# Where three tiles of x return to, and when the decode rows and the closing products run, in a hybrid decoder step

## The chip, the cores and the metric

The kernel runs on one core of one Trainium2 chip. The metric is device time in microseconds (us), the median of three runs. A profiled execution gives a span, the time from its first to its last instruction, and a time of its own that also holds what lies around the span.

## The reference, cut to what matters

One layer of a decoder over 512 prompt tokens and 8 x 4 = 32 sample tokens, at width 1024: RMSNorm, one input projection, two token mixers (sparse attention with three branches, and a gated MLP over chunks), and then the part that the change touches:

```
pa = (o * silu(za)) @ w_pa
pb = (sgu * silu(zb)) @ w_pb
merged = sigmoid(ra) * pa + sigmoid(rb) * pb        # ra, rb: 1024 wide each
x_new  = x + merged @ w_o                           # 1024 x 1024
y      = x_new * rsqrt(mean(x_new**2) + eps) * final_g
```

So the end of the layer needs the gates ra and rb until the products pa and pb have been multiplied by them, the original x again for the residual, and a sum of squares over a whole row of 1024 before any value of y can be written.

## The kernel before, in words

The kernel is written engine by engine: five instruction streams (SP for loads, POOL, ACT, DVE, PE) that walk the same list `ORDER`, built by `plan()` at line 176, and each stream does its share of every entry. What an entry waits for is written out with semaphores. So the place of an entry in `ORDER` sets its place in the stream of every engine that takes part in it; an engine that waits in one entry starts nothing of a later one.

Every float32 product is done as three passes over a high and a low half of each operand ("split" on ACT makes the high half of a weight block, "low" on DVE the low half). Weights come in blocks of 256 columns, called slots, in two halves each, through a ring of three raw buffers. `load_raw` (line 731) issues the load of a half; it belongs to the entry "low" of an earlier half, and it first waits until that half's low part is made and, where the decode rows read the raw half themselves, until those rows are done.

The tokens are four tiles of 128 prompt rows (0 to 3) and the 32 sample rows, called the decode rows (`NT`). The two stages at the end are:

- **Slots P0 to P3** (the products with w_pa and w_pb, eight groups of 12 matmuls each). For each of the eight blocks dt of 128 merged channels, and for both halves hf of the tokens, DVE multiplies the product by the gate in place (line 1605), adds the two (line 1609), ACT makes the high half (line 1177) and DVE the low half (line 1614, entry "mlo", counted by the semaphore `m_lo`, 1 to 16). The gates are the 16 tiles `sig` of 544 columns; those of rb for block dt are used up when "mlo" of that block is done. Those of ra hold the merged values, which the decode rows still read later.
- **Slots WO0 to WO3** (the product with w_o, 256 columns of y each). Each slot has four groups of 24 matmuls, one for each tile of prompt rows, and one of 64 small matmuls for the decode rows (line 1757). The order of the groups is that of `tiles` in `plan()`: WO0 has tile 0, its decode rows, tiles 1 and 2, the decode rows of WO1, tile 3; in WO1 to WO3 the decode rows of the next slot stand ahead of tile 3. Groups alternate between two PSUM banks, so a group can start when DVE has read the group before the last. DVE adds the product to x in place (line 1621), ACT squares the sum and accumulates (line 1007).

For the first add of a tile, x must have been loaded again. Tile 0 and the decode rows are loaded before the P slots (lines 797 to 800). Tiles 1 to 3 go to `xr`, into space where the operands of the P products lie, and their entry "load_x" stands behind the last P group (line 802).

What closes the kernel: "fg" (line 1622) multiplies columns 0 to 767 of a tile by final_g and collects its partial sum of squares, "fs", "fsum" and "fin" of `NT` finish the decode rows (a small product on PE spreads their sums), and "fin" of a tile makes the root (DVE, then ACT's square root, then four small steps on DVE), multiplies and stores: ACT the columns 0 to 511 with its own store (lines 1185 and 1187), DVE columns 768 to 1023 and 512 to 767 (lines 1658 and 1660), whose store SP issues (line 815). In slot WO3, "fin" of a tile stands right behind that tile's product.

Of the kernel before, what the change touches and what calls it, by code (L numbers as in the profile page):

```python
# [165 lines left out]
def rows_of(s):  # L166

    return ("main", s, NT, 0)
# [7 lines left out]
def plan():  # L176
    order, groups = [], []
    for s, (name, kind, _, _) in enumerate(SLOTS):
        if kind in ("tm", "wo"):
            tiles = [("main", s, i, 0) for i in range(NT)]  # L180
            if s == 0:
                a, b = tiles, [("main", 1, i, 0) for i in range(NT)]
                tiles = [a[0], a[1], b[0], b[1], ("main", 0, NT, 0), rows_of(1), a[2], a[3], b[2], rows_of(2), b[3]]
            elif s == 1:
                continue
            else:
                if name == "WO0":
                    tiles.insert(1, rows_of(s))
                if s + 1 < len(SLOTS) and SLOTS[s + 1][1] == kind:
                    tiles.insert(-1, rows_of(s + 1))  # L190
            groups += tiles
        elif kind == "tr":
            groups += [("main", s, a, hf) for a in range(2) for hf in range(2)]
        else:
            groups += [("main", s, a, hf, y) for a in range(2) for hf in range(2) for y in range(2)]
# [146 lines left out]
    while state["n"] < len(groups):  # L342
        s = groups[state["n"]]
        main(1)
        if last:
            order.append(last)
        last = None
        if s[1] == SLOT["WO2"] and not by_rows(s) and s[2]:
            order.append(("fg", s[2] - 1))
        if s == ("main", SLOT["WO2"], NT - 1, 0):  # L350
            order.append(("fs",))
        if len(s) == 5:
            if s[4]:
                last = ("mlo", 2 * (s[1] - SLOT["P0"]) + s[2], s[3])
            if s == ("main", SLOT["P3"], 1, 1, 1):
                order += [last, ("load_x",)]
                last = None
        elif s[1] == SLOT["WO3"] and not by_rows(s):
            order += [("fg", NT - 1), ("fsum",), ("fin", NT)] if s[2] == 0 else []
            order.append(("fin", s[2]))  # L360
    return order, units


# [111 lines left out]
def nsa_gmlp_layer(nc, x_p, x_s, ck_cmp, cv_cmp, ck_sel, cv_sel, ck_win, cv_win, pages, w_in, w1k, w1v, w_sp,  # L475
# [4 lines left out]
    with ctx:  # L480
# [103 lines left out]


        xr_slots = U[:, 0:5120].rearrange("p (i c) -> p i c", i=5)
        xr = [xr_slots[:, (i + 4) % 5, :] for i in range(NT + 1)]

        bank = [ctx.enter_context(nc.psum_tensor(n, [P, 512], F32)) for n in ("m0", "m1", "t0", "t1", "s0", "s1", "s2", "o")]
        M, TB, S, O = bank[0:2], bank[2:4], bank[4:7], bank[7]  # L590
# [138 lines left out]
        @block.sync  # L729
        def _(sp):  # L730
            def load_raw(r):
                s, hf = divmod(r, 2)
                if s >= len(SLOTS):
                    return
                name, kind, c0, w = SLOTS[s]
                if r >= NRAW:
                    sp.wait_ge(lo_done, r - NRAW + 1)
                    g = rows_of((r - NRAW) // 2)
                    if by_rows(g):
                        sp.wait_ge(main_done, MAIN_AT[g] + 1)  # L740
                dst = raw[:, r % NRAW, :, 0:w]
                ks = slice(4 * hf, 4 * hf + 4)
                if name.startswith("ZA"):

                    n = int(name[2])
                    for g in range(G):
                        a = c0 + g * 256 + n * 128
                        sp.dma_start(raw[:, r % NRAW, :, g * 128:g * 128 + 128],
                                     w_dram[:, ks, a:a + 128]).then_inc(raw_loaded[r % NRAW], 16)
                elif kind == "wp" and hf == 0:  # L750

                    for g in range(G):
                        sp.dma_start(raw[64 * g:64 * g + 64, r % NRAW, :, 0:w],
                                     w_pa.rearrange("(g k d) n -> g d k n", g=G, k=J)[g, :, :, c0:c0 + w]).then_inc(raw_loaded[r % NRAW], 16)
                elif kind == "wp":
                    sp.dma_start(dst, w_pb.rearrange("(k p) n -> p k n", p=P)[:, :, c0:c0 + w]).then_inc(raw_loaded[r % NRAW], 16)
                elif kind == "wo":
                    sp.dma_start(dst, wo_dram[:, ks, c0:c0 + w]).then_inc(raw_loaded[r % NRAW], 16)
                else:
                    sp.dma_start(dst, w_dram[:, ks, c0:c0 + w]).then_inc(raw_loaded[r % NRAW], 16)  # L760


            def load_x(i):
                sp.dma_start(x_in[0:n_sp(i), i, :], x_p[tok(i), :] if i < NT else x_s).then_inc(x_loaded[i], 16)

            load_x(0)
            load_raw(0)
            load_raw(1)
            load_x(1)
            load_raw(2)  # L770
            for i in FIRST[2:]:
                load_x(i)
            n_win = 0
            for s in ORDER:
                if s[0] == "low":
                    load_raw(2 * s[1] + s[2] + NRAW)
                elif s[0] == "load_params":
                    sp.dma_start(prm[:, D:N_PARAM], params[:, D:N_PARAM]).then_inc(const_loaded, 16)
                    sp.dma_start(cst[:, P:NC_CONST], consts[:, P:NC_CONST]).then_inc(const_loaded, 16)
                    sp.dma_start(pages_sb[:, :], pages).then_inc(small_loaded, 16)  # L780
                    sp.dma_start(ws_raw, w_sp).then_inc(small_loaded, 16)
                elif s[0] == "load_w1":
                    sp.dma_start(w1_at[0], w1k.rearrange("(j p) n -> p j n", p=P)).then_inc(w1_loaded[0], 16)
                    sp.dma_start(w1_at[1], w1v.rearrange("(j p) n -> p j n", p=P)).then_inc(w1_loaded[1], 16)
                elif s[0] == "xt" and s[2] == 0 and s[1] % 5 in (1, 3):

                    for b in range(2 * n_win, 2 * n_win + 2):
                        sp.dma_start(sk_win[b, 0:512 - TQ, :], ck_win[b, TQ:512, :]).then_inc(win_out, 16)
                        sp.dma_start(sv_win[b, 0:512 - TQ, :], cv_win[b, TQ:512, :]).then_inc(win_out, 16)
                    n_win += 1  # L790
                elif s[0] == "tt":
                    sp.wait_ge(p_turned, s[1] + 1)
                    for n in range(BY_SYNC):
                        sp.dma_start(*block_move(s[1], n)).then_inc(p_moved[s[1] % 4], 16)
                elif s[0] == "oz" and s[1] == NT - 1:

                    sp.wait_ge(p_used, len(UNITS))
                    sp.dma_start(xr[0][:, :], x_p[tok(0), :]).then_inc(xr_loaded[0], 16)
                    for j in range(4):
                        sp.dma_start(x_rows[32 * j:32 * j + 32, :, :], in_quarters(x_s)[:, j, :, :]).then_inc(xr_loaded[NT], 16)  # L800
                    sp.dma_start(pm("final_g"), final_g).then_inc(fg_loaded, 16)
                elif s[0] == "load_x":
                    sp.wait_ge(main_done, MAIN_AT[("main", SLOT["P3"], 1, 1, 1)] + 1)
                    for i in range(1, NT):
                        sp.dma_start(xr[i][:, :], x_p[tok(i), :]).then_inc(xr_loaded[i], 16)
                elif s[0] == "fin":
                    i = s[1]
                    k = FINS.index(i)
                    if i == NT:
                        sp.wait_ge(f_out, k + 1)  # L810
                        for j in range(4):
                            sp.dma_start(in_quarters(y_s)[:, j, :, :], x_rows[32 * j:32 * j + 32, :, :]).then_inc(y_out, 16)
                        continue
                    sp.wait_ge(f_out, k + 1)
                    sp.dma_start(y_p[tok(i), FIN_CUT:D], xr[i][:, FIN_CUT:D]).then_inc(y_out, 16)
            sp.wait_ge(y_out, 16 * (4 + 2 * NT))
            sp.wait_ge(win_out, 16 * 2 * NB)
            sp.wait_ge(out_done, 16 * N_OUT)
            sp.wait_ge(cmp_out, 32)
# [137 lines left out]
        def _(act):  # L957
            for s in ORDER:
# [35 lines left out]
                elif kind == "main" and SLOTS[s[1]][1] != "wp":  # L994
                    name, mk = SLOTS[s[1]][0], SLOTS[s[1]][1]
                    n = MAIN_AT[s]
                    if mk == "wo":
# [6 lines left out]
                        else:  # L1004
                            act.wait_ge(m_lo, 16)
                        x = xr[i][:, 256 * c:256 * c + 256] if i < NT else x_rows[:, c, :]
                        nc.scalar.activation(U[:, 5120:5120 + x.shape[1]], x, ACT.Square,
                                             accum_out=st[:, 20 + 4 * i + c:21 + 4 * i + c]).then_inc(f_ssq, 1)
                        continue
                    act.wait_ge(main_done, n + 1)  # L1010
# [180 lines left out]
        def _(dve):  # L1191
# [24 lines left out]
            for s in ORDER:  # L1216
# [417 lines left out]
                elif kind == "fin":  # L1634
# [15 lines left out]
                    if i == NT:  # L1650
# [2 lines left out]
                            ins = v.scalar_tensor_tensor(x_rows[r, :, :], x_rows[r, :, :], root[r, :], in_quarters(pm("final_g"))[r, j, :, :],  # L1653
                                                         ALU.mult, ALU.mult)
                        ins.then_inc(f_out, 1)
                        continue
                    x = xr[i][:, 768:D]
                    v.scalar_tensor_tensor(x, x, root, pm("final_g")[:, 768:D], ALU.mult, ALU.mult)
                    x = xr[i][:, FIN_CUT:768]
# [391 lines left out]
```

## Time and profile before

| | |
|---|---|
| median of three runs | 603.98 us (603.53 to 605.56) |
| the profiled execution's own time | 604.81 us |
| its span | 603.1 us |
| PE busy | 561.1 us (93%), 5102 matmuls |
| DVE busy | 335.5 us (56%) |
| ACT busy | 266.4 us (44%) |
| POOL busy | 152.7 us (25%) |
| mean granted TensorE clock | 0.977 |

Times inside the execution are counted from the start of the span. Busy shares are means over stages that differ; which wait ended last in a stage is read from the chain of waits and from the timelines of the engines in that stage. In a timeline, a bracket at the end of a row gives the idle time of the engine just before it and what ended it.

### The profile page before, as it was taken

The numbers are of one execution on the slowest core, as the hardware profiler recorded it, in microseconds if no ns is written. First come the engines' busy times: TensorE is split into PE (matmuls) and PEld (weight loads), VectorE is DVE, ScalarE is ACT, GpSimd is POOL, SyncE is SP. The second block draws the span as 40 slices with busy tenths as digits, with TensorE's granted clock in tenths as the row PEclk, the third lists the DMA queues.
The fourth block names the chain that finished last, engine by engine and source line by source line (L and its number), as shares of the span: only waits on it lengthen the run. The fifth ranks groups of instructions, "written<-read, shape, count | busy, mean of one in ns | idle before, by whom it ended". The sixth has DMA issues, their size and how long they took to land.

```text
span 603.1 us, 12786 instructions
## 1 busy us (share of the span) xinstructions
PE 561.1 (93%) x5102; PEld 504.8 (84%) x5102; DVE 335.5 (56%) x826; ACT 266.4 (44%) x601; POOL 152.7 (25%) x273
## 2 busy tenths in 40 slices
PE   6899999999898999998999999999986999998992
PEld 4899999999797998897797876767765999998992
DVE  5632223687957673354365488677760467662375
ACT  5543435436423452432324378677770542321333
POOL 0015333111101132622500036657785000000000
PEclk9999999999969999999999999999996999998998
DMA  9447821462416344662832156655532533206104
GB/s 300 157 115 217 283 82 52 161 242 68 126 32 215 105 123 124 232 226 77 292 92 63 36 139 173 161 148 117 149 100 67 149 89 107 86 6 241 36 2 148
DMA packets 61068, 80.52 MB, mean 134 GB/s; under 512 B 8273, under 2 KB 49745, under 8 KB 60754
## 3 DMA queue, kind: packets, MB, share of 16 engines
q1 hardware_dynamic: 48768, 49.44, 27.3%
q0 software_dynamic: 11520, 29.14, 15.5%
q10 hardware_dynamic: 722, 1.12, 0.5%
q8 instruction: 41, 0.67, 0.4%
q14 instruction: 17, 0.14, 0.1%
HBM read 65.23 MB, written 8.13 MB: 122 GB/s over the span
## 4 chain that ended last, share of the span: by engine, by line
PE 58%; DVE 5%; ACT 2%; issue 2%; POOL 1%; DMA 1%; ACTq 0%; SPq 0%; DVEq 0%
PE m L1673 39%; PE s L1980 4%; PE o L1987 3%; PE t L1882 1%; PE s L1855 1%; POOL U L937 1%; PE s L1856 1%; PE s L1858 1%; PE t L1819 1%; DMA U<-in_x_p 1%; PE o L1941 1%; PE s L1896 1%; DVE w_lo L1254 1%; PE t L1960 1%; PE t L1953 1%
## 5 line engine op out<-in xcount | busy, mean ns | idle before, releaser
L1673 PE MATMUL m<-h_hi,w_hi 128*128 128x272 f32 x448 | 134.6, 301 | 0.5 <-DVE w_lo L1254 0.5
L1673 PE MATMUL m<-h_hi,w_lo 128*128 128x272 f32 x448 | 129.6, 289 | 0.0
L1673 PE MATMUL m<-h_lo,w_hi 128*128 128x272 f32 x448 | 129.4, 289 | 0.0
L1673 PE MATMUL m<-w_hi,h_hi 128*128 128x256 f32 (+2 forms) x360 | 105.3, 292 | 4.4 <-DVE U L1621 2.0
L1673 PE MATMUL m<-w_lo,h_hi 128*128 128x256 f32 (+2 forms) x360 | 102.8, 285 | 0.0
L1673 PE MATMUL m<-w_hi,h_lo 128*128 128x256 f32 (+2 forms) x360 | 102.7, 285 | 0.0
L1254 DVE TENSOR_TENSOR w_lo<-raw,w_hi 128x1024 fp32r<-128x1024 f32 (+2 forms) x62 | 71.2, 1154 | 50.6 <-ACT w_hi L985 50.4
L937 POOL DMA_DIRECT2D U<-p_turn x144 | 75.5, 532 | 88.2 <-DVE p_turn L1584 83.7
L1673 PEld LDWEIGHTS m<-h_hi,w_hi 128*128 128x128 f32 x448 | 84.9, 190 | 11.8 <-issue 10.1
L1673 PEld LDWEIGHTS m<-h_lo,w_hi 128*128 128x128 f32 x448 | 85.2, 190 | 0.0
L1673 PEld LDWEIGHTS m<-h_hi,w_lo 128*128 128x128 f32 x448 | 85.1, 190 | 0.0
L1673 PEld LDWEIGHTS m<-w_hi,h_hi 128*128 128x128 f32 (+1 forms) x360 | 68.6, 191 | 6.2 <-DVE U L1621 2.3
L1673 PEld LDWEIGHTS m<-w_lo,h_hi 128*128 128x128 f32 (+1 forms) x360 | 68.9, 191 | 0.1
L1673 PEld LDWEIGHTS m<-w_hi,h_lo 128*128 128x128 f32 (+1 forms) x360 | 68.7, 191 | 0.1
L985 ACT CAST w_hi<-raw 128x1024 fp32r<-128x1024 f32 (+2 forms) x62 | 60.9, 989 | 0.6 <-DMA raw<-in_w_in 0.5
L1409 DVE TENSOR_TENSOR xt_sb<-t,xt_sb 64x512 fp32r<-64x512 f32 x64 | 44.1, 689 | 9.9 <-PE s L1858 5.2
L1100 ACT CAST xt_sb<-t 64x512 fp32r<-64x512 f32 x56 | 32.5, 580 | 38.1 <-PE t L1819 36.8
L1562 DVE CUSTOM_DVE_ANT_0 U<-s,cst 128x512 f32<-128x512 f32 (+3 forms) x64 | 28.7, 485 | 21.7 <-PE s L1980 21.7
L1163 ACT ACTIVATE U<-U,st 128x512 f32<-128x512 f32 (+3 forms) x64 | 30.7, 551 | 17.5 <-DVE st L1575 17.5
L1673 PE MATMUL m<-x_hi,w_lo 128*128 128x272 f32 x128 | 36.8, 288 | 0.0
L1673 PE MATMUL m<-x_hi,w_hi 128*128 128x272 f32 x128 | 36.8, 287 | 0.0
L1673 PE MATMUL m<-x_lo,w_hi 128*128 128x272 f32 x128 | 36.8, 287 | 0.0
(296 smaller groups left out, 959.0 us busy)
## 6 DMA issues: line engine op xcount, KB each, us to landing
raw<-in_w_in SPq DMA_DIRECT2D x36, 512.0 KB, 4.0
U<-in_x_p SPq DMA_DIRECT2D x8, 512.0 KB, 6.9
raw<-in_w_o SPq DMA_DIRECT2D x8, 512.0 KB, 3.6
U<-p_turn POOLq DMA_DIRECT2D x36, 64.0 KB, 2.6
raw<-in_w_in SPq DMA_DIRECT2D x8, 256.0 KB, 3.3
U<-in_ck_win POOLq DMA_DIRECT2D x8, 256.0 KB, 3.3
U<-in_cv_win POOLq DMA_DIRECT2D x8, 256.0 KB, 6.2
raw<-in_w_pa SPq DMA_DIRECT2D x8, 256.0 KB, 4.8
```

The lines of the kernel that those rows point to most:

```text
L937: pool.dma_start(*block_move(s[1], n)).then_inc(p_moved_pool[s[1] % 4], 16)
L985: ins = nc.scalar.copy(hi, x)
L1100: ins = nc.scalar.copy(turned(xt_hi, r, g, b), TB[t % 2][64 * g:64 * g + 64, :].rearrange("p (q o n) -> p q o n", q=4, o=2))
L1163: ins = nc.scalar.activation(pb[u][:, j, 0:n], pb[u][:, j, 0:n], ACT.Copy, scale=st[:, m + 12 + j:m + 13 + j])
L1254: ins = v.tensor_tensor(lo, x, hi.bitcast(F32), ALU.subtract)
L1409: ins = v.tensor_tensor(turned(xt_lo, r, g, b), TB[(t + m - n) % 2][64 * g:64 * g + 64, :].rearrange("p (q o n) -> p q o n", q=4, o=2), tu ...
L1562: v.tensor_tensor_reduce(pb[u][:, a, 0:n], S[k % 3][:, 0:n], cs("causal")[:, 512 - n:512], 1.0, -3e38, ALU.add, ALU.max, st[:, m + a:m + a ...
L1673: ins = mm(out, lhs(a, k), rhs(b, k), start=(k == 0 and a + b == 0), stop=(k == n - 1 and a == 1))
L1819: ins = pe.transpose(tb[:, q * P:(q + 1) * P], x[:, (2 * q + r) * P:(2 * q + r + 1) * P], ident)
L1855: mm(out[:, 0:256], w, xt_hi[:, x], start=(j == 0), stop=False, skip_group_check=True)
L1980: mm(S[k % 3][:, 0:n], qT[r, 2 * jh + jj, tok(i)], kT[r, y, 0:n], start=True, stop=True).then_inc(p_scored, 1)
L1987: ins = mm(O[64 * g:64 * g + 64, 256 * jh:256 * jh + 256].rearrange("p (j a r) -> p j a r", j=2, a=4), v_tok[:, y, k, g * DH:(g + 1) * DH] ...
```

## The change

The diff does three things.

1. The single entry "load_x" becomes three, one for each tile, behind "mlo" of the blocks 1, 3 and 6 (second half), and each waits for `m_lo` at 4, 8 and 14 in place of the end of the P products. Tiles 1, 2 and 3 of x now go into pairs of gate tiles of rb that are used up by then (numbers 11 and 12, 13 and 14, 0 and 1 of `sig`). ACT's unused squares go to the first columns of `U`.
2. In WO2 the decode rows of WO3 stand ahead of tile 2 in place of tile 3. With that "fs" stands behind tile 2, and "fsum", "fin" of the decode rows and "fg" of tile 3 behind tile 3 of WO2; before, these three stood behind tile 0 of WO3.
3. The two closing products of DVE leave "fin" and become the entry "fout", which stands behind the product and the residual add of the next tile (behind the last "fin" for tile 3).

```diff
-                    tiles.insert(-1, rows_of(s + 1))
+                    tiles.insert(-2 if name == "WO2" else -1, rows_of(s + 1))
...
         if last:
-            order.append(last)
+            order += [last] + {(1, 1): [("load_x", 1)], (3, 1): [("load_x", 2)], (6, 1): [("load_x", 3)]}.get(last[1:], [])
         last = None
         if s[1] == SLOT["WO2"] and not by_rows(s) and s[2]:
             order.append(("fg", s[2] - 1))
-        if s == ("main", SLOT["WO2"], NT - 1, 0):
-            order.append(("fs",))
+            order += {2: [("fs",)], 3: [("fsum",), ("fin", NT), ("fg", NT - 1)]}.get(s[2], [])
...
             if s == ("main", SLOT["P3"], 1, 1, 1):
-                order += [last, ("load_x",)]
+                order.append(last)
                 last = None
         elif s[1] == SLOT["WO3"] and not by_rows(s):
-            order += [("fg", NT - 1), ("fsum",), ("fin", NT)] if s[2] == 0 else []
+            order += [("fout", s[2] - 1)] if s[2] else []
             order.append(("fin", s[2]))
+    order.append(("fout", NT - 1))
...
-        xr = [xr_slots[:, (i + 4) % 5, :] for i in range(NT + 1)]
+        sig_flat = U[:, 5120:13824]
+        xr = [xr_slots[:, 4, :]] + [sig_flat[:, n * T:n * T + 1024] for n in (11, 13, 0)] + [xr_slots[:, 3, :]]
...
-                    sp.wait_ge(main_done, MAIN_AT[("main", SLOT["P3"], 1, 1, 1)] + 1)
-                    for i in range(1, NT):
-                        sp.dma_start(xr[i][:, :], x_p[tok(i), :]).then_inc(xr_loaded[i], 16)
+                    i = s[1]
+                    sp.wait_ge(m_lo, (4, 8, 14)[i - 1])
+                    sp.dma_start(xr[i][:, :], x_p[tok(i), :]).then_inc(xr_loaded[i], 16)
...
-                        nc.scalar.activation(U[:, 5120:5120 + x.shape[1]], x, ACT.Square,
+                        nc.scalar.activation(U[:, 0:x.shape[1]], x, ACT.Square,
...
-                        continue
+                elif kind == "fout":
+                    i = s[1]
+                    root = st[:, 10 + i:11 + i]
                     x = xr[i][:, 768:D]
                     v.scalar_tensor_tensor(x, x, root, pm("final_g")[:, 768:D], ALU.mult, ALU.mult)
                     x = xr[i][:, FIN_CUT:768]
```

## Rows read from the trace of the kernel before

**Rows 1.** The head of the page.
```profile
span 603.1 us, 12786 instructions
```

**Rows 2.** Chain that ended last: start us, length us, engine, line, count.
```profile
542.15 6.44 DMA U<-in_x_p
...
550.63 13.11 PE m L1673 x96
563.74 1.03 PE m L1757 x64
564.77 11.52 PE m L1673 x96
```

**Rows 3.** Timeline of PE in the w_o slots: start us, length us, instruction.
```profile
546.64 0.27 PE L1673 MATMUL m<-w_hi,h_lo 128*128 128x256 f32 x1
...
549.17 1.10 PE L1757 MATMUL m<-raw,U 128*32 128x64 f32 x64 [2.25 <-DVE U L1621]
550.63 0.39 PE L1673 MATMUL m<-w_hi,h_hi 128*128 128x256 f32 x1 [0.36 <-DVE U L1621]
...
591.00 0.39 PE L1673 MATMUL m<-w_hi,h_hi 128*128 128x256 f32 x1 [1.62 <-DVE U L1621]
```

**Rows 4.** Stretches of 1 us: five engines' busy time, granted clock, DMA share, GB/s.
```profile
551.00:552.00 1.00, 1.00 (x7) 1.00 (x6) 0.99 (x2) 0.12 (x2) 0.00 (x0) 0.50 0.39 99
...
592.00:593.00 1.00, 1.00 (x10) 1.00 (x10) 0.76 (x5) 0.13 (x2) 0.00 (x0) 1.00 0.95 307
```

**Rows 5.** Timeline of SP's queue: start us, length us, issues.
```profile
541.18 0.92 SPq L758 DMA_DIRECT2D raw<-in_w_o  x2
...
542.15 1.59 SPq L805 DMA_DIRECT2D U<-in_x_p  x3
```

**Rows 6.** Line L805, the three loads of x.
```profile
DMA to landing us min/median/max: 6.4/7.2/8.0
```

**Rows 7.** Line L758, weight loads issued between 535 and 541.8 us.
```profile
DMA to landing us min/median/max: 3.5/3.5/3.5
```

**Rows 8.** Timeline of DVE in P1 and P2: the fourth and eighth "mlo".
```profile
503.06 0.44 DVE L1614 TENSOR_TENSOR h_lo<-U,h_hi 128x272 fp32r<-128x272 f32 x1
...
515.08 0.44 DVE L1614 TENSOR_TENSOR h_lo<-U,h_hi 128x272 fp32r<-128x272 f32 x1
```

**Rows 9.** Timeline of DVE from the end of WO2.
```profile
580.38 0.42 DVE L1621 SCALAR_TENSOR_TENSOR U<-m,U 128x256 f32<-128x256 f32 x1 [1.04 <-PE m L1673]
...
583.20 0.42 DVE L1621 SCALAR_TENSOR_TENSOR U<-m,U 128x256 f32<-128x256 f32 x1 [1.09 <-PE m L1673]
...
584.78 0.16 DVE L1643 TENSOR_SCALAR st<-s 128x1 f32<-128x1 f32 x1
585.72 0.16 DVE L1203 RECIPROCAL st<-st 128x1 f32<-128x1 f32 x1 [0.78 <-ACT st L1181]
...
588.54 0.21 DVE L1643 TENSOR_SCALAR st<-st 128x1 f32<-128x1 f32 x1
...
589.86 0.48 DVE L1658 SCALAR_TENSOR_TENSOR U<-U,st,prm 128x256 f32<-128x256 f32 x1
...
590.53 0.42 DVE L1621 SCALAR_TENSOR_TENSOR U<-m,U 128x256 f32<-128x256 f32 x1
591.62 0.21 DVE L1643 TENSOR_SCALAR st<-st 128x1 f32<-128x1 f32 x1 [0.67 <-ACT U L1007]
```

**Rows 10.** Timeline of ACT in the same stretch.
```profile
584.19 1.28 ACT L1181 ACT_TABLE_LOAD   x1
...
589.86 0.72 ACT L1185 ACTIVATE U<-U,st 128x512 f32<-128x512 f32 x1 [0.87 <-DVE st L1210]
590.61 0.36 ACTq L1187 DMA_DIRECT2D out_y_p<-U  x1
591.07 0.42 ACT L1007 ACTIVATE U<-U 128x256 f32<-128x256 f32 x1 [0.49 <-DVE U L1621]
...
599.10 0.72 ACT L1185 ACTIVATE U<-U,st 128x512 f32<-128x512 f32 x1 [0.87 <-DVE st L1210]
```

## The prediction

> **What bounds the kernel now.** I read the head of the page first: the span is 603.1 us [rows 1], the profiled execution took 604.81 us, so 1.71 us lie around the span. The three runs have a median of 603.98 us (603.53 to 605.56); the profiled execution is 0.83 us above it. I work the sum on the profiled execution and take it off the median.
>
> The next view was the chain that ended last, from the P slots to the end. The reader is to see that it is PE nearly all the way, with one foreign piece: at 542.15 us the chain leaves PE and follows a load of x for 6.44 us, and it is back on PE at 550.63 [rows 2]. The timeline of PE shows the hole. Tile 2 of WO0 issues its last matmul at 546.64; the decode rows of WO1 start only at 549.17, after 2.25 us of idle, and tile 3 at 550.63 after another 0.36 us; DVE's residual add (L1621) is named as what ended both [rows 3]. DVE had nothing else to do: it waited for x of tile 1, and PE waited for the PSUM bank of that tile. In the table by stretches the granted clock from 551 to 552 is 0.50, the lower of its two levels (1.2 against 2.4 GHz), while from 592 to 593 it is 1.00 [rows 4]. The price of the low clock is in the chain: four groups of 24 matmuls take 13.11 us from 550.63 and 11.52 us from 564.77, at full clock [rows 2]. That is 1.59 us lost, and 0.12 us for one matmul at full clock.
>
> The last view was DVE and ACT from 580 us. There PE is ahead and DVE and ACT hand each other one chain. It begins with tile 3 of WO2 (L1621 at 580.38), has the root of the decode rows (L1643 at 584.78) and that of tile 0 (L1643 at 588.54), and then repeats for tiles 1 to 3 [rows 9]. PE's last tile waits 1.62 us for it [rows 3], with the clock still at 1.00 behind that pause [rows 4]. So there are two places to gain: the hole at 547, and the chain behind 580.
>
> **The loads of x.** SP issues the three loads at 542.15, right behind two weight halves of w_o at 541.18 [rows 5]; those waited for the decode rows of WO0, and in SP's queue they stand ahead of the loads of x. The loads land 6.4 to 8.0 us after their issue [rows 6].
>
> With the change, the first load waits for the fourth "mlo" and the second for the eighth, which DVE starts at 503.06 and 515.08 [rows 8]. Even at the slowest landing of 8.0 us they are there by 511.5 and 523.5, and the first add that needs one comes behind 543. The third load does not come early. Its entry stands behind "mlo" of block 6, in the middle of P3, but the entry "low" that stands two groups ahead of it makes SP wait for the decode rows of WO0. So it goes out at about 542.15, as now. That is early enough: its add comes when tile 3 is done, and 542.15 + 8.0 = 550.15.
>
> Without the wait, PE can go on at 546.64 + 0.12 = 546.76, the decode rows of WO1 take 1.03 us [rows 2], and tile 3 starts at 547.79 in place of 550.63: **2.84 us**. What is late next? The decode rows need the second half of WO1; issued at 541.18 with 3.5 us to landing [rows 7] it is there at 544.7, 2.1 us ahead. Tile 3 ends 24 x 0.12 = 2.88 us after its start, at 550.67, half a microsecond behind the latest landing of x. A late third load does not stop PE at once: two groups can be issued ahead, so PE stands only if the add is not done by about 553.5, which is a landing at about 553, 10.9 us after issue.
>
> With no pause left there, I take the low clock as gone too: **1.59 us**. Its bounds are 0 and 1.59.
>
> On SP, the two early loads stand in the queue ahead of weight halves. SP waits for an "mlo" at 503 and 515; what is queued behind it is the load of a later weight half, which itself waits for a "low" of the next slot's middle, some microseconds later. I cost that at nothing; the bound is a weight half later by one x transfer, and PE uses such a half a whole slot (eight groups) later. The new place of ACT's squares costs nothing: the operand space of P is free when `m_lo` is 16, and ACT waits for that already.
>
> **The decode rows one tile sooner.** The matmuls are the same, so PE gains nothing. On DVE, from 580.38 to 588.54 there are now 8.16 us [rows 9]: the add and "fg" 1.58 (583.20 to 584.78), twice; idle 1.09 for PE; the root and the products of the decode rows 3.76 (584.78 to 588.54); and 0.15 left for "fs". With the change "fs" stands ahead of 580.38, and then come 1.58, 3.76, "fg" of tile 3, and the add of tile 0, whose product has long been there. From that add to the root of its tile it is 1.09 us (590.53 to 591.62), because ACT's square stands between. "fg" is 1.58 less the add of 0.42, so 1.16; together 7.59 us, 0.57 less. What an add really occupies of DVE's stream is a little less than its 0.42, so I take **0.5 us** (bounds 0.3 and 0.6). The table load of 1.28 us [rows 10] ahead of the square root keeps its place: it starts 0.99 us behind the add of a tile now (583.20 to 584.19), and DVE's root step comes 1.58 behind that add in both orders.
>
> "fsum" now makes PE wait for "fs", which DVE reaches just ahead of 580.38, about when PE ends tile 3. Even half a microsecond there is covered: DVE asks for tile 0 of WO3 at about 586.9 where it was ready at 583.1. If that cover went, it would cost its own length.
>
> **The closing products behind the next add.** Call F the time at which the root of tile 0 is ready, 589.86. Now DVE does two products (0.67 us to 590.53), the add of tile 1, and the next root step starts at 591.62, F + 1.76 [rows 9]. With the change the add starts at F. But ACT has its own closing work there: the multiplication of 0.72 us at F, the issue of its store at 590.61 for 0.36 us, and only then the square, which starts at 591.07 [rows 10]. If the square must stand behind the issue, it starts no earlier than 590.97, and 0.55 us later (591.07 to 591.62) the root step: F + 1.66. So one tile gains at most 0.10 us. If the issue doesn't hold ACT's stream, the square starts at F + 0.75 and the root step at F + 1.30: 0.46 us for one tile. The two products on DVE lie beside the square and end at F + 0.42 + 0.67 = F + 1.09, before either, so I see no loss. Three tiles gain 0 to 0.3 us in the first case and 1.4 us in the second. I take the first, at **0.1 us**, because the row of the issue lies right between the two ACT rows.
>
> The Trainium skill, "TensorE: Matmul & The Clock Gate", section "Architectural detail: the array is 16× 32×32, not 1× 128×128", says that the queues of ACT and DVE are strictly first in, first out. By that the square stands behind the store's issue and the gain is 0.1 us; without it the sum would be 1.3 us larger. No row here shows a square waiting on an issue alone, since DVE's add ended only just before it.
>
> **Sum.** 2.84 + 1.59 + 0.5 + 0.1 = 5.03 us. The profiled execution would go from 604.81 to 599.8 us, its span from 603.1 to 598.1, and the median from 603.98 to 599.0 us.
>
> **Rivals.**
> *ACT's store issue holds nothing.* The chain at the end gains 1.4 in place of 0.1 us: 597.7 us. For it: the square starts 0.10 us behind the issue and was released by DVE, so no row proves that it had to wait. Against it: the issue has a place of its own in ACT's order.
> *The clock falls all the same.* Either the low stretch at 551 is not due to the pause, or the new pause of PE in WO3 brings one: DVE reads tile 0 of WO3 at 586.9 and not at 583.2, so PE, done with tile 1 some 2.9 us behind 583.1, stands for most of a microsecond. Price 1.59 us by the row at 551: 600.6 us. Against it: 1.62 us of pause at 589.4 left the clock at 1.00.
> *The third load is the new wait, and the kernel gets slower.* It still goes out at 542.15, behind two weight halves, and it does not return during the projections as the change says. If it landed 16 us after its issue, at 558.2, PE would stand from 553.5, about 5.2 us, and lose the clock for 1.59 us: 6.8 us against a gain of 5.0, so 605.8 us. It decides from a landing at 10.9 us; the kernel is slower than before from about 14.3 us. Against it: with two more x loads beside it the slowest landed at 8.0.
> *The end gains nothing at all*, because PE's wait in "fsum" or ACT's order gives the 0.6 us back: 599.6 us, inside the forecast's own range.
>
> **How the numbers follow.** The forecast, with the last rival in it, has a chance of 0.67 (598.2 to 599.9), ACT's free issue 0.12, the clock 0.14, the late third load 0.07. About 0.3% (1.8 us) is what a measurement of this kernel can tell from no change: 602.2 to 605.8. The first three cases lie below it; of the last I put 0.04 within and 0.03 above. Faster 0.93, same 0.04, slower 0.03. The range goes from 597.1 (ACT's free issue, and half a microsecond of scatter between runs) to 601.0 (the clock's case, likewise).
>
> **What would show it.** After the change the chain of waits has no load of x behind the P slots; PE goes from tile 2 of WO0 to the decode rows of WO1 without a pause, and the clock from 551 to 555 is 1.00. SP issues one x load near 503, one near 515 and the last near 542. In the timeline of ACT, the square of tiles 1 to 3 of WO3 starts right behind the store's issue, and the closing period, 3.08 us from one root to the next now (589.86 to 599.10 for three), is 2.97 to 3.08. A period of 2.6 would show ACT's issue free. A pause of PE between 547 and 554 that ends with a load, or a clock of 0.5 in w_o, would make the prediction wrong.

## The result and the profile after

The change took the median from 606.34 us (13 runs, 603.53 to 609.0) to 601.16 us (13 runs, 599.6 to 603.75): a ratio of 0.9917 (0.9892 to 0.9941), which is 5.0 us less (3.6 to 6.5). The forecast was 599.0 us in a range of 597.1 to 601.0. In this comparison the gain has the size of the forecast, but the level does not: the three runs shown before had a median of 603.98 us, and the same kernel in 13 runs, those three among them, has 606.34.

The profiled execution took 601.22 us, against 604.81 before. First the head of its page and the chain that ended last, from 470 us on (start us, length us, engine, line, count; L1676 is L1673 of before). The first row is one unbroken piece of PE: the last gate products, the P slots and tile 0 of WO0. Below it stands the same piece of the kernel before.

```profile
span 599.5 us, 12789 instructions
PE 561.1 (94%) x5102; PEld 504.8 (84%) x5102; DVE 335.6 (56%) x826; ACT 266.4 (44%) x601; POOL 152.7 (25%) x273
```
```profile
472.21 69.14 PE m L1676 x552
...
542.38 5.85 PE m L1676 x48
...
549.26 11.52 PE m L1676 x96
...
561.81 8.68 PE m L1676 x72
```
```profile
470.90 69.14 PE m L1673 x552
```

The piece of the chain that followed a load of x [rows 2] is gone, and the four groups behind the decode rows of WO1 take 11.52 us where they took 13.11. The 69.14 us are the same as before, but they begin at 472.21, not 470.90: this execution was 1.31 us behind at that point, ahead of everything that was changed.

SP's queue shows when the loads of x went out (L806, L805 before), and line L806 how long they took:

```profile
504.84 0.35 SPq L806 DMA_DIRECT2D U<-in_x_p  x1
...
516.85 0.34 SPq L806 DMA_DIRECT2D U<-in_x_p  x1
520.64 22.77 SPq L759 DMA_DIRECT2D raw<-in_w_o  x4
543.47 0.49 SPq L806 DMA_DIRECT2D U<-in_x_p  x1
```
```profile
DMA to landing us min/median/max: 3.5/4.1/6.3
```

Two go out during the projections; the third does not. The group of four weight loads that spans 520.64 to 543.41 holds the queue until the decode rows of WO0 are done, and only then does it leave, 1.3 us later than the three of before [rows 5], which is the lag of this execution. It lands at 549.8 at the latest, and DVE asks for it at 552.33, where it waits for PE.

Last, DVE in the w_o slots: the first add of WO0 before (L1621) and after (L1622), then the end of WO2 and WO3 (L1644 is a root step), and ACT around one tile's end:

```profile
540.08 0.42 DVE L1621 SCALAR_TENSOR_TENSOR U<-m,U 128x256 f32<-128x256 f32 x1 [0.98 <-PE m L1673]
```
```profile
541.39 0.42 DVE L1622 SCALAR_TENSOR_TENSOR U<-m,U 128x256 f32<-128x256 f32 x1 [0.98 <-PE m L1676]
...
577.41 0.42 DVE L1622 SCALAR_TENSOR_TENSOR U<-m,U 128x256 f32<-128x256 f32 x1
...
578.99 0.16 DVE L1644 TENSOR_SCALAR st<-s 128x1 f32<-128x1 f32 x1
...
584.99 0.21 DVE L1644 TENSOR_SCALAR st<-st 128x1 f32<-128x1 f32 x1 [0.58 <-ACT U L1008]
...
586.31 0.42 DVE L1622 SCALAR_TENSOR_TENSOR U<-m,U 128x256 f32<-128x256 f32 x1
...
588.07 0.21 DVE L1644 TENSOR_SCALAR st<-st 128x1 f32<-128x1 f32 x1 [0.68 <-ACT U L1008]
...
591.14 0.21 DVE L1644 TENSOR_SCALAR st<-st 128x1 f32<-128x1 f32 x1 [0.67 <-ACT U L1008]
...
594.19 0.21 DVE L1644 TENSOR_SCALAR st<-st 128x1 f32<-128x1 f32 x1 [0.65 <-ACT U L1008]
```
```profile
586.31 0.73 ACT L1186 ACTIVATE U<-U,st 128x512 f32<-128x512 f32 x1 [0.87 <-DVE st L1211]
587.07 0.35 ACTq L1188 DMA_DIRECT2D out_y_p<-U  x1
587.52 0.42 ACT L1008 ACTIVATE U<-U 128x256 f32<-128x256 f32 x1 [0.49 <-ACT U L1186]
```

From the add of tile 3 in WO2 (577.41) to the root step of tile 0 (584.99) it is 7.58 us, before 8.16 [rows 9]. From there the steps are 3.08, 3.07 and 3.05 us. What released ACT's square was DVE before [rows 10]; now it is ACT's own multiplication, with the store's issue between. DVE's add of that tile ended at 586.73 and the multiplication at 587.04, and still the square starts at 587.52, 0.10 us behind the end of the issue (587.42).

The sum over the two profiled executions: the residual add of tile 0 in WO0 at 541.39 and that of tile 3 in WO2 at 577.41 are 36.02 us apart. Before they were at 540.08 and 580.38 [rows 9], 40.30 us apart: 4.28 us less. With 0.58 and 0.04 from the end that is 4.90 us, and 1.31 us were lost ahead of it: 3.59 us, the 3.6 by which the span is shorter.

### The profile page after: what moved, and what is told of

Same layout as the page of the kernel before. It is cut to its first block, busy times and chain, and to the rows that moved or that the text cites. A ratio compares the mean times of both kernels' runs of the same rounds, so it can differ in the third digit from the quotient of the medians.

```text
span 599.5 us, 12789 instructions
## 1 busy us (share of the span) xinstructions
PE 561.1 (94%) x5102; PEld 504.8 (84%) x5102; DVE 335.6 (56%) x826; ACT 266.4 (44%) x601; POOL 152.7 (25%) x273
## 4 chain that ended last, share of the span: by engine, by line
PE 58%; DVE 6%; ACT 2%; issue 2%; POOL 1%; DMA 0%; ACTq 0%; DVEq 0%
PE m L1676 39%; PE s L1983 4%; PE o L1990 3%; PE t L1885 1%; PE s L1858 1%; POOL U L938 1%; PE s L1859 1%; PE s L1861 1%; PE t L1822 1%; PE o L1944 1%; PE s L1899 1%; DVE w_lo L1255 1%; PE m L1760 1%; PE t L1963 1%; PE t L1956 1%
## 5 line engine op out<-in xcount | busy, mean ns | idle before, releaser
L1676 PE MATMUL m<-h_hi,w_hi 128*128 128x272 f32 x448 | 135.3, 302 | 0.5 <-DVE w_lo L1255 0.5
L1676 PE MATMUL m<-h_hi,w_lo 128*128 128x272 f32 x448 | 130.3, 291 | 0.0
L1676 PE MATMUL m<-h_lo,w_hi 128*128 128x272 f32 x448 | 130.0, 290 | 0.0
L1676 PE MATMUL m<-w_hi,h_hi 128*128 128x256 f32 (+2 forms) x360 | 104.6, 291 | 3.1 <-issue 1.9
L1676 PE MATMUL m<-w_lo,h_hi 128*128 128x256 f32 (+2 forms) x360 | 102.0, 283 | 0.0
L1676 PE MATMUL m<-w_hi,h_lo 128*128 128x256 f32 (+2 forms) x360 | 101.9, 283 | 0.0
L1676 PEld LDWEIGHTS m<-h_hi,w_hi 128*128 128x128 f32 x448 | 85.6, 191 | 11.8 <-issue 10.1
L1676 PEld LDWEIGHTS m<-h_lo,w_hi 128*128 128x128 f32 x448 | 85.9, 192 | 0.0
L1676 PEld LDWEIGHTS m<-h_hi,w_lo 128*128 128x128 f32 x448 | 85.7, 191 | 0.0
L1676 PEld LDWEIGHTS m<-w_hi,h_hi 128*128 128x128 f32 (+1 forms) x360 | 67.9, 189 | 4.8 <-issue 2.1
L1676 PEld LDWEIGHTS m<-w_lo,h_hi 128*128 128x128 f32 (+1 forms) x360 | 68.2, 189 | 0.1
L1676 PEld LDWEIGHTS m<-w_hi,h_lo 128*128 128x128 f32 (+1 forms) x360 | 68.0, 189 | 0.1
L1676 PE MATMUL m<-x_hi,w_lo 128*128 128x272 f32 x128 | 36.8, 288 | 0.0
L1676 PE MATMUL m<-x_hi,w_hi 128*128 128x272 f32 x128 | 36.8, 287 | 0.0
L1676 PE MATMUL m<-x_lo,w_hi 128*128 128x272 f32 x128 | 36.8, 287 | 0.0
```

The source lines that it names most:

```text
L1676: ins = mm(out, lhs(a, k), rhs(b, k), start=(k == 0 and a + b == 0), stop=(k == n - 1 and a == 1))
```

## Experiments

My theory after the result had two parts: the terms add as in the forecast, and the level (and so the miss) comes from PE's low clock in places that the change does not touch. The rivals were a third load that is waited for, ACT's issue holding nothing, and a low clock that pauses of PE do not cause.

**Each part alone.** The first run has the edits of part 1 (loads of x, `xr`, the place of the squares), the second those of part 2 (decode rows, "fs", "fsum", "fin"), the third those of part 3 ("fout"), as the diff above shows them, each on the kernel before.

> Part 1 alone: the three loads of x in their new places, the end of the kernel as before. If the wait of DVE for x of tile 1 was the whole hole (my theory), PE goes from tile 2 of WO0 to the decode rows of WO1 without a pause, the granted clock from there to the end of WO1 is 1.00, and the four groups from tile 3 on take 11.5 us in place of 13.1: 4.3 us from the residual add of tile 0 in WO0 to that of tile 3 in WO2, and some 0.993 of the time before. The rest of the end, from that add to the end of the span, stays at 22.7 us. Rival: if the third load, which still leaves behind the decode rows of WO0, is the next wait, a pause of PE that ends with a load shows between tile 3 of WO0 and tile 1 of WO1, and the gain is under 2.8 us.

Measured: 601.56 us, ratio 0.9932 (0.9917 to 0.9948), 4.1 us (3.1 to 5.0). From the first add of WO0 (540.02) to that of tile 3 in WO2 (576.05) 36.03 us, so 4.27 us less; no pause of PE that a load ends. Part 1 is nearly the whole gain.

> Part 2 alone: the decode rows of WO3 ahead of tile 2 in WO2, and their closing steps behind tile 3 of WO2. My theory: PE gains nothing, DVE loses the 1.1 us in which it waited for PE at tile 0 of WO3 and gets back the 0.5 us of ACT's square, so from the add of tile 3 in WO2 to the root step of tile 0 it is 7.6 us in place of 8.16; the hole in WO0 stays, and the time goes down by 0.5 to 0.6 us, 0.999, less than the runs can tell. Rival: the small product that spreads the sums now makes PE wait and the order costs more than it gives: 8.2 us or more on that stretch.

Measured: 604.24 us, ratio 0.9982 (0.9960 to 1.0004). On the stretch 7.58 us (584.33 to 591.91). The time can't tell it from nothing, the trace can.

> Part 3 alone: the two closing products of DVE behind the next tile's add. My theory: ACT's multiplication and the issue of its store stand ahead of its next square, so the step from one root to the next stays at 3.0 to 3.08 us and the time changes by 0 to 0.2 us. Rival (ACT's issue holds nothing): a step of 2.6 us, 1.4 us less for the kernel.

Measured: 604.87 us, ratio 1.0006 (0.9986 to 1.0026); steps of 3.08, 3.07 and 3.05 us. The hole in WO0 was there as before, 2.24 and 0.37 us of idle PE. But the clock did not fall. The rows are stretches: start and end, length, busy time of PE, PEld, DVE, ACT and POOL, then granted clock, DMA share and GB/s; first of the kernel before, then of part 3 alone:

```profile
160.00:180.00 20.00, 17.37 (x108) 16.59 (x107) 12.86 (x24) 4.57 (x8) 1.01 (x2) 0.74 0.21 62
450.00:470.00 20.00, 12.62 (x83) 10.64 (x84) 3.00 (x10) 4.40 (x15) 9.42 (x20) 0.74 0.24 57
545.00:560.00 15.00, 12.39 (x147) 12.03 (x146) 4.10 (x7) 4.24 (x12) 0.00 (x0) 0.89 0.54 189
```
```profile
160.00:180.00 20.00, 16.81 (x115) 15.81 (x113) 13.84 (x26) 5.38 (x9) 1.39 (x2) 0.83 0.25 74
450.00:470.00 20.00, 12.59 (x78) 9.90 (x75) 2.74 (x16) 4.65 (x15) 10.29 (x21) 0.74 0.26 60
545.00:560.00 15.00, 12.39 (x160) 12.03 (x159) 4.10 (x7) 4.26 (x12) 0.00 (x0) 1.00 0.62 214
```

The same hole, 12.39 us of PE in both third rows, has a clock of 0.89 in the one and 1.00 in the other. So the low clock behind the hole is paid in some executions and not in others.

**The hole filled.** On the kernel before:

```diff
+                    if s == rows_of(SLOT["WO1"]):
+                        for k in range(19):
+                            mm(S[1][:, 0:256], h_hi[:, k % KD, tok(2)], w_hi[:, SLOT["WO0"] % 2, k % KD, 0:256], start=True, stop=True)
                     if ks[0] == 0:
                         wait_main_bank(pe, n)
```

> The kernel before, with 19 matmuls that nothing reads put on PE where it stood still ahead of the decode rows of WO1 (19 x 0.12 = 2.2 us). The wait for x stays, only PE is not idle in it. If the pause brought the low clock, the stretch from 551 to 555 is at 1.00, the four groups from tile 3 of WO0 on take 11.5 us in place of 13.1, and the kernel gains about 1.5 us while the add of tile 1 still waits for x at the same time. If the clock fell for another reason (the burst of loads from 542 to 550, say), it is at 0.50 there all the same and the kernel gains nothing.

Measured: 604.78 us, ratio 0.9988 (0.9974 to 1.0003), 0.7 us (-0.2 to 1.6). The clock was 1.00 from 545 to 560, and the add of tile 1 still came at the end of the load. That is about half of the 1.5 us expected, which the interval just includes. A filled hole that gains less on average than the 1.59 us of one profile fits with a fall that comes only in some executions. The run does not show that the pause brings the fall, since the hole left open, in the run with part 3 alone, had 1.00 as well.

**The changed kernel again, and what moves its level.**

> The changed kernel once more, as the base for the next ones. The sum of my steps takes 4.9 us off in its one profile; the level around it is what the forecast missed. Theory: what moves the level from run to run is how long PE stays at the low clock in the stretches near 166 to 176 and 452 to 465 us, so against another profile of the same kernel only these two stretches differ by more than 0.5 us, and the time follows the mean granted clock (some 0.4 us for each 0.001). Rival: the level comes from the loads or from POOL's transfers; then the difference lies elsewhere and the clock does not go with it. Ratio to before 0.991 to 0.993.

Measured: 601.52 us, ratio 0.9940 (0.9916 to 0.9963), 3.6 us (2.2 to 5.1). Its interval and that of the first comparison overlap from 0.9916 to 0.9941. The time of a run goes with its mean granted clock: of 29 runs of the kernel before that the first four experiments share, the shortest (603.49 us) had 0.982 and the longest (608.97 us) 0.971, and over all 29 the correlation of time and clock is -0.85; of the eight here, 600.03 us came with 0.978, 604.04 with 0.972.

The changed kernel in its first profile was 1.31 us late at the start of the long piece, and the reason is one row, the second of before's three above against this one:

```profile
450.00:470.00 20.00, 12.61 (x73) 10.70 (x70) 1.61 (x8) 4.23 (x14) 9.27 (x19) 0.66 0.26 57
```

The clock of that stretch was 0.66 and not 0.74, and 73 matmuls were done in it in place of 83.

That only these two stretches would differ did not come true. The two profiles of the changed kernel differ at a third place, from 276 us on (first profile, then this one), and the profile of part 2, an execution of 608.22 us, differs from before's at a fourth, near 19 us (before, then part 2):

```profile
276.00:279.00 3.00, 3.00 (x73) 2.44 (x73) 0.69 (x1) 0.59 (x1) 0.00 (x0) 1.00 0.02 5
```
```profile
276.00:279.00 3.00, 3.00 (x39) 2.20 (x37) 0.69 (x1) 0.00 (x0) 0.00 (x0) 0.50 0.02 5
```
```profile
19.00:22.00 3.00, 3.00 (x27) 2.97 (x26) 2.53 (x5) 2.63 (x6) 0.06 (x1) 1.00 0.70 272
```
```profile
19.00:22.00 3.00, 3.00 (x16) 3.00 (x15) 2.57 (x5) 2.59 (x6) 0.00 (x0) 0.50 0.61 231
```

Each costs about 1.5 us. With part 2, PE starts the long piece 3.82 us later than before (474.72 against 470.90), though nothing ahead of it was changed. The start of the same matmuls, compared one by one, shows where: 0.23 us of it come ahead of 18 us, 1.45 between 18 and 25, 1.55 between 276 and 281, 0.48 between these two and 0.11 behind them. So the level moves in at least four places, and the two that I fill below are not the ones that made this execution longer than before's. Of the 13 profiles of all runs, five have the clock at 0.50 near 20 us, and five near 277.

**ACT's issue.** On the changed kernel, tiles 0 to 2 stored by SP as whole rows:

```diff
-                        act.wait_ge(f_out_act, FINS.index(i))
-                        nc.scalar.dma_start(y_p[tok(i), 0:FIN_CUT], x).then_inc(y_out, 16)
+                        if i == NT - 1:
+                            act.wait_ge(f_out_act, FINS.index(i))
+                        if i == NT - 1:
+                            nc.scalar.dma_start(y_p[tok(i), 0:FIN_CUT], x).then_inc(y_out, 16)
...
-                    sp.dma_start(y_p[tok(i), FIN_CUT:D], xr[i][:, FIN_CUT:D]).then_inc(y_out, 16)
+                    c0 = FIN_CUT if i == NT - 1 else 0
+                    if c0 == 0:
+                        sp.wait_ge(f_out_act, k)
+                    sp.dma_start(y_p[tok(i), c0:D], xr[i][:, c0:D]).then_inc(y_out, 16)
...
```

> The changed kernel, with the stores of tiles 0 to 2 issued by SP as whole rows, so that ACT issues only the last. If ACT's issue of 0.36 us holds its next square (my theory), the square starts some 0.03 us behind the multiplication and the step from one root to the next falls from 3.07 to 2.6 us, 1.3 us for the three. Rival: the issue holds nothing and something else sets the start of the square; the step stays at 3.0 or more.

Measured: 599.51 us, ratio 0.9909 (0.9877 to 0.9940), 2.0 us under the changed kernel beside it; the intervals of the two overlap, and the steps of the trace carry the reading. The square follows the multiplication at once:

```profile
586.86 0.72 ACT L1189 ACTIVATE U<-U,st 128x512 f32<-128x512 f32 x1 [0.87 <-DVE st L1216]
587.49 0.40 ACT L1011 ACTIVATE U<-U 128x256 f32<-128x256 f32 x1
...
589.33 0.73 ACT L1189 ACTIVATE U<-U,st 128x512 f32<-128x512 f32 x1 [0.87 <-DVE st L1216]
589.96 0.40 ACT L1011 ACTIVATE U<-U 128x256 f32<-128x256 f32 x1
```

The square starts 0.63 us behind the start of the multiplication, where it was 1.21 (586.31 to 587.52). The step is 2.47 us (586.86 to 589.33), less than I expected: with the issue its wait for the end of the multiplication went too. The run took out both, so it does not part them; the rows of the changed kernel do: there the square waits until 587.52, with its add done at 586.73 and the multiplication done at 587.04, and only the issue of 0.35 us stands in between. So ACT's issue does hold its stream, and the forecast's choice stands.

**ACT's closing work later.** On the changed kernel, the multiplication and the store of tile i behind the square root of tile i + 1:

```diff
-                    if i < NT:
-                        act.wait_ge(f_inv, FINS.index(i) + 1)
...
+                    if 0 < i < NT:
+                        act_out(i - 1)
+                elif kind == "fout" and s[1] == NT - 1:
+                    act_out(NT - 1)
```

> The changed kernel, with ACT's multiplication and store of a tile behind the square root of the next tile, where ACT waits for DVE's four small steps anyway. If ACT's closing work ahead of the next square is what keeps the step at 3.07 us, the square now starts 0.54 us behind the root, and the step is 2.4 us: 2.0 us less at the end, 0.988 to 0.990 of the time before. Rival: PE becomes the bound (a tile takes it 2.83 us) and the step falls only to 2.8.

Measured: 598.62 us, ratio 0.9885 (0.9857 to 0.9914), 2.9 us under the changed kernel beside it. The root steps are 2.32 us apart (583.46, 585.78, 588.10, 590.42). PE was not the bound: it had done its tiles ahead and paused once, 0.68 us.

**The pauses filled.** The low clock near 166 to 176 and 452 to 465 us begins in or right behind pauses of PE: 0.7 and 1.9 us near 161 to 165 (waiting for DVE, and ahead of the products of line L1837), 3.2 and 4.2 us near 450 to 459 (waiting for transfers of `p_turn`). The rows are PE's in the first profile of the changed kernel.

```profile
161.51 1.13 PE L1812 MATMUL t<-wsT,U 128*128 128x128 f32 x8 [0.71 <-DVE U L1323]
...
164.55 6.74 PE L1837 MATMUL s<-U,za 128*128 128x62 f32 x32 [1.91 <-issue]
...
453.62 1.12 PE L1990 MATMUL o<-U,v_tok 128*64 128x256 f32 x4 [3.23 <-DMA U<-p_turn]
...
458.90 1.12 PE L1990 MATMUL o<-U,v_tok 128*64 128x256 f32 x4 [4.16 <-DMA U<-p_turn]
```

I filled them with matmuls that nothing reads, all on the changed kernel; first the later ones:

```diff
+                    if k == 0 and u >= len(UNITS) - 2:
+                        pe.wait_ge(p_masked, J * len(UNITS))
+                        for x in range((24, 32)[u - len(UNITS) + 2]):
+                            mm(S[1][:, 0:272], h_hi[:, x % KD, 0:128], h_lo[:, x % KD, 0:272], start=True, stop=True)
```

> The changed kernel, with 24 and 32 matmuls that nothing reads where PE stands still for 3.2 and 4.2 us near 450 to 459, waiting for POOL's transfers. If the pauses bring the low clock there (my theory), the clock stays at 1.00 from 452 to 466, the three groups behind take 9.0 us in place of 10.2 to 11.6, and the kernel gains 2 to 3.5 us on the changed one, with less scatter between runs. Rival: the clock falls for another reason (the transfers, or the kind of products ahead of the pauses), and nothing is gained.

Measured: 603.12 us, ratio 0.9971 (0.9953 to 0.9990), 1.6 us more than the changed kernel. The place was wrong by one product, and the chain shows it: the 32 stood behind the next three groups, on PE's own path.

```profile
459.81 9.24 PE m L1676 x72
469.05 4.02 PE s L1990 x32
```

Yet the three groups took 9.24 us, 2.37 us less than the 11.61 of the changed kernel's profile. With `u in (13, 14)` in the condition the matmuls stand in the pauses:

> As the run before with filled pauses near 450 to 459, but the 24 and 32 matmuls now stand ahead of the two products that really wait; there the 32 stood one product too late and cost 4.0 us on PE's own path. Theory (the pauses bring the low clock): the clock from 452 to 466 is 1.00, the three groups behind take 9.2 us, and the changed kernel gains 2 to 3 us, to some 0.989 of the time before. Rival: the clock falls there although PE is busy, and nothing is gained.

Measured: 600.44 us, ratio 0.9909 (0.9876 to 0.9942). The clock is 1.00 from 450 to 470 and the three groups take 9.26 us, but its own profile had the stretch from 160 to 180 at 0.66. Alone it is not clear of the changed kernel's interval.

For the earlier pauses, 5 matmuls ahead of the spatial product of tile 0 and 14 ahead of the products of line L1837:

```diff
+                    if i == 0:
+                        for x in range(5):
+                            mm(O[:, 0:272], h_hi[:, x % KD, 0:128], h_lo[:, x % KD, 0:272], start=True, stop=True)
...
+                    if c == 5:
+                        for x in range(14):
+                            mm(O[:, 0:272], h_hi[:, x % KD, 0:128], h_lo[:, x % KD, 0:272], start=True, stop=True)
```

> The changed kernel, with 5 and 14 matmuls that nothing reads in the two pauses of 0.7 and 1.9 us near 161 to 165. Theory (the pauses bring the low clock of 165 to 176): the clock stays at 1.00 there, the 32 small products behind take 3.4 us in place of 5.7 to 7.1, as their like at 106 to 110 us do, and the kernel gains 2 to 4 us. Rival: the small products themselves, which fill PE little, bring the low clock; then it falls some microseconds later and the gain is under 1 us.

Measured: 598.09 us, ratio 0.9875 (0.9843 to 0.9907). The 32 small products take 3.75 us, in the changed kernel's profile 6.74. The rival came in part: in this profile the clock fell later, to 0.50 from 178 to 180 us, in a pause of 2.79 us ahead of 178.40. In the profile of the next run the same pause (2.79 us ahead of 180.58) left it at 1.00.

**All of it: late closing work and both fillings.**

> The changed kernel with ACT's late multiplication and store (2.2 us less at the end) and both fillings. If the three effects lie on PE's path one behind the other they add: 2.2 + 2 to 3 + 2 to 4 us below the changed kernel, 593 to 596 us, 0.980 to 0.984 of the time before, and the scatter between runs falls below 2 us because the stretches that made it are gone. Rival: where the clock is kept up in one place it falls in another; then the sum of the granted clock does not rise and the gain stays near 2 us.

Measured: 594.81 us in six runs (594.09 to 596.2), ratio 0.9816 (0.9785 to 0.9848): 11.1 us (9.2 to 13.0) under the kernel before, as expected from the sum. The same three stretches:

```profile
160.00:180.00 20.00, 17.56 (x146) 16.52 (x146) 16.07 (x32) 5.39 (x9) 1.90 (x2) 1.00 0.30 94
450.00:470.00 20.00, 19.34 (x148) 17.37 (x145) 3.31 (x11) 5.31 (x17) 9.29 (x20) 1.00 0.26 60
545.00:560.00 15.00, 15.00 (x237) 14.55 (x236) 5.78 (x10) 4.95 (x16) 0.00 (x0) 1.00 0.28 87
```

The mean granted clock of the six runs is 0.992 to 0.995, that of the kernel before beside them 0.971 to 0.979, so the clock did not fall elsewhere by as much as it was kept up here. That is the test of the cause in these places: with PE kept busy the clock stays at 1.00 and the time falls. It is no test of the scatter. These six runs lie within 2.1 us, where under 2 was expected, and the twelve of the kernel before within 5.6 (603.86 to 609.46), but the six runs with part 1 alone lie within 1.7 us too, with none of these pauses filled. And this profile still has the clock at 0.50 from 19 to 22 us and from 275 to 278, the two places that were not filled.

## Why the prediction was wrong, point by point

**The level: the step that failed.** "Take it off the median", and "half a microsecond of scatter between runs". The base of the sum, 603.98 us, is the term that was mis-sized: the median of three was 2.4 us under that of 13. The forecast took 5.03 us off 603.98; off 606.34 it would have given 601.3, and 601.16 was measured. That three such short runs came together looks like chance: of the 73 runs of that kernel on record 10 took 603.98 us or less. What the runs showed in place of one level are low stretches of the clock, ahead of all that was changed, that are there in some executions and not in others, or have another length (near 19, 166, 276 and 452 us). The low stretches near 166 and 452 stood in the page of before, in its row of the clock (40 slices of the span, in tenths of full speed); those near 19 and 276 were not in that execution:

```profile
PEclk9999999999969999999999999999996999998998
```

Two slices of 6, and the forecast priced the clock only at the 8 behind them, at 551. The runs of one kernel lie up to 5.9 us apart, so a base of three runs needed a margin of microseconds, and the range had 0.5.

That the gain of the first comparison, 5.0 us, equals the forecast is in part luck. The second comparison gave 3.6 us, and the medians of all runs on record, several series taken together (73 before, 21 after), are 605.56 and 601.25 us, 4.3 us apart. By these, 1.6 us of the miss is the base, and 0.7 us is a gain smaller than forecast.

**The loads of x, 2.84 us.** Right in place, a little large. From the first add of WO0 to the chain's start of tile 3 it is 7.87 us now (541.39 to 549.26) and was 10.55 (540.08 to 550.63): 2.68 us. The forecast let the decode rows start 0.12 us behind tile 2's last matmul and take 1.03 us; they start 0.20 us behind it (547.96 to 548.16) and tile 3 comes 1.10 behind that. The third load stayed where the forecast put it and nothing waited for it. The early loads cost nothing: the long piece that holds the P slots takes 69.14 us in both.

**The low clock, 1.59 us.** Right for the profile, mis-sized as a mean: 13.11 us became 11.52, but the run with part 3 alone had the hole at full clock. The forecast's bounds, 0 and 1.59, were right and the point at their upper end was not: as a mean it is smaller. The other terms measured 2.68, 0.58 and 0.04 us, 3.30 together, so the 4.3 us of all runs leave about 1.0 for it, an estimate. How often the fall comes is open; of three profiles with the hole unfilled (before, part 2, part 3) two have it.

**The decode rows, 0.5 us.** Measured 0.58, and alone 0.58.

**The closing products, 0.1 us.** Measured 0.04, and the mechanism is shown: the square waits for the issue ahead of it, and without wait and issue on ACT the step falls from 3.07 to 2.47 us. By the Trainium skill, "TensorE: Matmul & The Clock Gate", section "Architectural detail: the array is 16× 32×32, not 1× 128×128", ACT's queue is strictly first in, first out; the trace agrees, with the square 0.10 us behind the end of the issue.

**The rivals.** ACT's free issue: refuted. The clock: the hole is closed and the clock is 1.00 from 545 to 560; the new pause in WO3 came, 0.67 us ahead of 584.47, and the clock from 584 to 590 was 1.00. The late third load: in neither profile of the changed kernel does anything wait for it.

## What to carry to other kernels

A gain worked out on one profile is a difference; before it is taken off a median, look whether the executions of the same kernel agree, and what in the profile could be another length next time. A second profile of the same kernel shows places of low clock that the first does not have. Where PE pauses (here 1.9 to 4.2 us), the pause may cost a second time through the clock behind it; filling it with matmuls that nothing reads is a cheap test, but only in the very place of the pause (one product further on it cost 4.0 us). Behind a long last chain of two engines, look at what each does between getting a result and handing the next one on, and move that, the store's issue included, to where the engine waits anyway.

## What was not expected of the hardware

The same pause of PE (2.24 to 2.25 us, then 0.36 to 0.37) was followed by a granted clock of 0.50 in one execution and of 1.00 in another. From 160 to 180 us the mean clock was 0.66, 0.74 or 0.83 in executions whose work there was the same. From 19 to 22 us and near 276 to 279 us the clock was 0.50 in some executions and 1.00 in others, about 1.5 us each time. And of ACT's 1.21 us between a multiplication and the next square only 0.35 us was the issue of the store; moving the store and its wait to another queue gave back 0.58.
